# PEER experts: a second group of 16 tokens by gathered rows, 360 tokens instead of 376 through the expert tables

### Which function is being tuned?

```python
# layer_forward, end:  h = h + peer_ffn(rms_norm(h, lp['norm2_g']), lp)     520 tokens (512 prompt + 8 sample), D_MODEL 1024
def peer_ffn(xn, lp):                                   # 8 heads, 128 keys a side, 16384 experts, top 16
    q = (x @ lp['peer_wq']).reshape(N, PEER_HEADS, 2, PEER_DHALF)
    s = jnp.einsum('nhcd,ckd->nhck', q, lp['peer_subkeys'])
    v1, i1 = lax.top_k(s[:, :, 0], PEER_TOPK)
    v2, i2 = lax.top_k(s[:, :, 1], PEER_TOPK)
    cand = (v1[..., :, None] + v2[..., None, :]).reshape(N, PEER_HEADS, PEER_TOPK * PEER_TOPK)
    sc, ci = lax.top_k(cand, PEER_TOPK)
    idx = e1 * N_KEYS + e2                              # e1, e2: the keys that ci names
    gate = jax.nn.softmax(sc, axis=-1)
    hid = jnp.einsum('td,thkd->thk', xb, u_tab[ib])
    hid = jax.nn.gelu(hid, approximate=False) * gb
    return jnp.einsum('thk,thkd->td', hid, v_tab[ib])
```

### What was edited?

`WIDES` groups of `WIDE` tokens take the place of the one group, and there are two. So 376 tokens through the tables become 360, and 144 by rows become 160. The queries' last unit becomes two units. The gathered tiles become 160 in each half of the expert stage, 32 of them with the heads laid over the partitions. In the first half the spread tokens of a group and in the second half its sum stand in one tile, `wide[n]`; `xw` is gone. The second group's turned tokens pass through the PSUM tiles `pH`. The dense gate matrix, the hidden-value scratch and every matmul's moving side through the tables are 360 wide.

```diff
 TQ = SEQ + DEC
 TT = 5
 SPARSE = 128
-WIDE = 16
-DT = TQ - SPARSE - WIDE
-UNITS = [(0, 125), (125, 125), (250, 126), (DT, SPARSE)]
+WIDE, WIDES = 16, 2
+DT = TQ - SPARSE - WIDES * WIDE
+UNITS = [(0, 120), (120, 120), (240, 120), (DT, SPARSE)]
 SLOTS = 10
 RW_HEAD, RW_DIM, RW_PROJ = 64, 512, 1792
 RB = RW_DIM // P
...
-SPREAD = [(0, 120), (120, 120), (240, 104), (344, 32)]
+SPREAD = [(0, 120), (120, 120), (240, 88), (328, 32)]
 TAIL = SPREAD[-1][1]
 TB = 4
...
+    units = lambda h: UN if h < PH else WIDES
     wv = ins["peer_wq"][0].rearrange("(c p) n -> p c n", p=P)
     uv = ins["peer_u"][0].rearrange("(a b) d -> a b d", b=KEYS)
...
-        Sw = s.sb("Sw", [P, 2, KEYS])
-        q16 = s.sb("q16", [P, 2, PH, WIDE])
-        bestw = s.sb("bestw", [P, 1, TOPK])
-        exw = s.sb("exw", [P, 1, 3, TOPK])
-        zw = s.sb("zw", [P, 1])
+        Sw = s.sb("Sw", [P, 2 * WIDES, KEYS])
+        q16 = s.sb("q16", [P, 2, WIDES, PH, WIDE])
+        bestw = s.sb("bestw", [P, WIDES, TOPK])
+        exw = s.sb("exw", [P, WIDES, 3, TOPK])
+        zw = s.sb("zw", [P, WIDES])
         U = [s.sb(f"U{b}", [P, D]) for b in range(2)]
         UT = [s.sb(f"UT{b}", [P, KD, P]) for b in range(2)]
...
-                for e in range(2):
-                    last = nc.tensor.matmul(pS[0:w, 2 * UN + e, :], q16[:, e, :, :].rearrange("p h t -> p (h t)"), kT[:, e, :],
-                                            start=True, stop=True)
+                for n in range(WIDES):
+                    for e in range(2):
+                        last = nc.tensor.matmul(pS[0:w, 2 * UN + 2 * n + e, :], q16[:, e, n, :, :].rearrange("p h t -> p (h t)"),
+                                                kT[:, e, :], start=True, stop=True)
                 last.then_inc(scored, 1)
 
...
-                sc(nc)(q16[:, e, h, :], acc[:, 1, h2 - WIDE:h2], ACT.Copy)
+                sc(nc)(q16[:, e, :, h, :], acc[:, 1, h2 - WIDES * WIDE:h2].rearrange("p (n t) -> p n t", n=WIDES), ACT.Copy)
                 sc(nc)(halves3(qT[:, e:e + 1, :]), acc[:, :, 0:h2], ACT.Copy).then_inc(queried, 1)
 
...
-            pairs(PH // 2, 0, 1)
+            pairs(PH // 2, 0, WIDES)
             look(PH // 2 - 1, 1)
-            look(PH // 2, 0, 1)
+            look(PH // 2, 0, WIDES)
 
         @blk.vector
...
-                for js in ((0, 1), (2, 3)) if h < PH else ((0,),):
+                for js in ((0, 1), (2, 3)) if h < PH else ((0, 1),):
                     top16([(best[:, j, h, :] if h < PH else bestw[:, j, :], ci[:, j, :],
...
             nc.vector.tensor_copy(gate_of[:, own], flat(2))
-            wide = slice(PH * TOPK, PH * TOPK + TOPK)
             chain(nc.vector.tensor_reduce(zw[:, :], exw[:, :, 2, :], AX.X, ALU.add))
             chain(nc.vector.reciprocal(zw[:, :], zw[:, :]))
-            nc.vector.tensor_scalar(gate_of[:, wide], exw[:, 0, 2, :], zw[:, 0:1], None, ALU.mult)
-            chain(nc.vector.scalar_tensor_tensor(out=idf[:, 0:TOPK], in0=exw[:, 0, 0, :], scalar=float(KEYS), in1=exw[:, 0, 1, :],
-                                                 op0=ALU.mult, op1=ALU.add))
-            nc.vector.tensor_copy(rows_of[:, wide], idf[:, 0:TOPK])
+            for n in range(WIDES):
+                wide, here = slice((PH + n) * TOPK, (PH + n + 1) * TOPK), slice(n * TOPK, (n + 1) * TOPK)
+                nc.vector.tensor_scalar(gate_of[:, wide], exw[:, n, 2, :], zw[:, n:n + 1], None, ALU.mult)
+                chain(nc.vector.scalar_tensor_tensor(out=idf[:, here], in0=exw[:, n, 0, :], scalar=float(KEYS), in1=exw[:, n, 1, :],
+                                                     op0=ALU.mult, op1=ALU.add))
+                nc.vector.tensor_copy(rows_of[:, wide], idf[:, here])
 
 
...
     KS = PH * TOPK
-    K = KS + TOPK
+    K = KS + WIDES * TOPK
     assert NB == 2 + 10 * PERIOD and EARLY == 2 * 20
...
+        turn_bank = [pV[0:2], pH]
         bank = lambda q, n: pV[(ND * q.off + n) % 3]
         u_in, v_in, m_in = ([s.sem(f"{n}{b}") for b in range(2)] for n in ("u_in", "v_in", "m_in"))
...
                     pe.wait_ge(x_lo, KD)
+                if not q.after(1):
+                    pe.wait_ge(x_rows, 3 + e)
                 if q.after(1):
                     pe.wait_ge(gated, q.count(2, e - 1))
...
-                        each = yw[:, (4 * b + k) * P:(4 * b + k + 1) * P]
-                        last = nc.tensor.transpose(pV[b][:, k * P:(k + 1) * P], each, c["ident"][:, :])
-                    last.then_inc(x_turned, 1)
+                for n in range(WIDES):
+                    pe.wait_ge(x_each, n + 1)
+                    for b in range(2):
+                        for k in range(4):
+                            each = wide[n][:, (4 * b + k) * P:(4 * b + k + 1) * P]
+                            last = nc.tensor.transpose(turn_bank[n][b][:, k * P:(k + 1) * P], each, c["ident"][:, :])
+                        last.then_inc(x_turned, 1)
                 for st in range(4):
                     turn(pe, Pair(0), st)
                 product_u(pe, Pair(0))
...
-                    act.wait_ge(x_turned, b + 2)
-                    sc(nc)(xw[:, b * 512:(b + 1) * 512], pV[b][:, :], ACT.Copy).then_inc(x_rows, 1)
+                for n in range(WIDES):
+                    for b in range(2):
+                        act.wait_ge(x_turned, 2 * n + b + 2)
+                        sc(nc)(wide[n][:, b * 512:(b + 1) * 512], turn_bank[n][b][:, :], ACT.Copy).then_inc(x_rows, 1)
                 for st in range(4):
...
-            pool.wait_ge(x_turned, 3)
+            pool.wait_ge(x_turned, 2 * WIDES + 1)
...
-            x, y = (pX, pX) if n % K < KS else (xw, yw)
+            x = y = pX if n % K < KS else wide[(n % K - KS) // TOPK]
             if n < K:
                 nc.vector.scalar_tensor_tensor(out=row[n % SLOTS], in0=row[n % SLOTS], scalar=1.0, in1=x[:, :],
                                                op0=ALU.mult, op1=ALU.mult, accum_out=hid[:, n:n + 1]).then_inc(spent, 1)
...
                     dve.wait_ge(own, 2)
-                    nc.vector.memset(pX[:, :], 0.0).then_inc(own, 1)
-                    dve.wait_ge(own, 3)
+                    for total in [pX] + wide:
+                        nc.vector.memset(total[:, :], 0.0).then_inc(own, 1)
+                    dve.wait_ge(own, 3 + WIDES)
                 else:
                     dve.wait_ge(spent, n)
...
-            nc.vector.tensor_copy(yw[:, :].rearrange("p (k h t) -> p k h t", k=KD, h=PH),
-                                  xn[:, :, DT + SPARSE:TQ].unsqueeze(2).to_broadcast([P, KD, PH, WIDE])).then_inc(x_each, 1)
+            for n in range(WIDES):
+                mine = slice(DT + SPARSE + n * WIDE, DT + SPARSE + (n + 1) * WIDE)
+                nc.vector.tensor_copy(wide[n][:, :].rearrange("p (k h t) -> p k h t", k=KD, h=PH),
+                                      xn[:, :, mine].unsqueeze(2).to_broadcast([P, KD, PH, WIDE])).then_inc(x_each, 1)
             for k in range(KD):
                 dve.wait_ge(x_hi, k + 1)
                 nc.vector.tensor_tensor(xl[:, k, :], xn[:, k, 0:DT], xh[:, k, :].bitcast(F32), ALU.subtract).then_inc(x_lo, 1)
             for st in range(4):
                 rest_u(dve, Pair(0), st)
-            dve.wait_ge(x_rows, 2)
-            nc.vector.memset(yw[:, :], 0.0)
+            dve.wait_ge(x_rows, 2 * WIDES)
             for e in range(2):
                 gate(dve, Pair(0), e)
...
 
-STORED = [(0, 112), (112, 112), (224, 112), (336, DT - 336)] + [(DT, SPARSE), (DT + SPARSE, WIDE)]
-
-
-def store_rows(nc, c, acc, ys, yw, outs):
-
-    N, OWN, LAST = len(STORED), len(STORED) - 2, len(STORED) - 1
+STORED = [(0, 120), (120, 120), (240, 120)] + [(DT, SPARSE)] + [(DT + SPARSE + n * WIDE, WIDE) for n in range(WIDES)]
+
...
-                if j == LAST:
+                if j > OWN:
                     pe.wait_ge(heads, 1)
-                    nc.tensor.matmul(pt[n % 4][0:w, :, :], head[:, :], yw[:, 512 * half:512 * half + 512].rearrange("p (q d) -> p q d", q=4),
+                    nc.tensor.matmul(pt[n % 4][0:w, :, :], head[:, :], wide[j - OWN - 1][:, 512 * half:512 * half + 512].rearrange("p (q d) -> p q d", q=4),
                                      start=True, stop=False)
                 for q in range(4):
                     x = acc[:, 4 * half + q, t0:t0 + w]
...
         hscr = nc.dram_tensor("scratch_hidden", (KEYS, EARLY, DT), F32, kind="Internal").ap()
-        rows_of = g.sb("rows_of", [P, PH * TOPK + TOPK], U32)
-        gate_of = g.sb("gate_of", [P, PH * TOPK + TOPK])
+        rows_of = g.sb("rows_of", [P, (PH + WIDES) * TOPK], U32)
+        gate_of = g.sb("gate_of", [P, (PH + WIDES) * TOPK])
         with ExitStack() as inner:
             b = open_in(inner)
             eT = b.sb("eT", [P, 3, DT])
             peer_choose(nc, ins, c, mixed, eT, rows_of, gate_of, hscr)
             peer_spread(nc, ins, c, mixed, eT, scr["gates"], mlast, hscr)
         ys = g.sb("ys", [P, D])
-        yw = g.sb("yw", [P, D])
```

(34 more changed lines are left out.)

### What does the profiler show before the change?

How to read it: one execution, slowest core, us unless ns; L and a number is a source line. 1 busy time by engine, 2 the same in 40 slices (tenths; PEclk the granted TensorE clock), 3 DMA queues, 4 the chain that set the end, 5 groups by cost and what they waited for, 6 DMA issues and landing times. The chain is left out here.

```text
span 2446.5 us, 44380 instructions
## 1 busy us (share of the span) xinstructions
PE 2252.9 (92%) x16806; PEld 1995.6 (82%) x16806; DVE 1645.6 (67%) x3392; ACT 783.2 (32%) x1394; POOL 842.3 (34%) x686
## 2 busy tenths in 40 slices
PE   8998996988698979999899889999999999999998
PEld 8898996765336967776588679999999999999997
DVE  6641764357763427994399457788778688888885
ACT  4232232214222211122377433333333333333321
POOL 3000000000230001322000146776777667777762
PEclk9999998979797989999899989999999999999999
DMA  4232002211773212223249878878887778888871
GB/s 126 61 110 92 4 4 68 78 57 49 222 259 113 81 61 61 70 74 123 77 133 232 206 296 314 313 292 303 328 288 282 270 264 323 332 312 327 330 278 35
DMA packets 256948, 443.43 MB, mean 181 GB/s; under 512 B 81600, under 2 KB 182395, under 8 KB 242076
## 3 DMA queue, kind: packets, MB, share of 16 engines
q1 hardware_dynamic: 206206, 261.41, 33.1%
q0 software_dynamic: 50176, 179.28, 19.4%
q10 hardware_dynamic: 414, 0.69, 0.1%
HBM read 399.02 MB, written 42.30 MB: 180 GB/s over the span
## 5 line engine op out<-in xcount | busy, mean ns | idle before, releaser
L2687 POOL TENSOR_TENSOR experts_VL<-experts_V,experts_VH 128x2048 fp32r<-128x2048 f32 x64 | 298.2, 4660 | 226.5 <-ACT experts_VH L2613 226.2
L2564 PE MATMUL experts_pV<-experts_GH,experts_VH 128*128 128x376 f32 x1024 | 360.3, 352 | 10.3 <-DVE keep_xT L2732 9.3
L2564 PE MATMUL experts_pV<-experts_GH,experts_VL 128*128 128x376 f32 x1024 | 344.0, 336 | 0.0
L2564 PE MATMUL experts_pV<-experts_GL,experts_VH 128*128 128x376 f32 x1024 | 342.9, 335 | 0.0
L2732 DVE TENSOR_TENSOR keep_xT<-experts_pV,keep_xT 128x376 f32<-128x376 f32 x512 | 273.3, 545 | 71.5 <-PE experts_pV L2564 71.2
L2551 PE MATMUL experts_pH<-keep_xl,experts_UH 128*128 128x376 f32 x704 | 236.7, 336 | 0.0
L2551 PE MATMUL experts_pH<-keep_xh,experts_UL 128*128 128x376 f32 x704 | 236.5, 336 | 0.0
L2551 PE MATMUL experts_pH<-keep_xh,experts_UH 128*128 128x376 f32 x704 | 236.2, 336 | 0.0
L2607 ACT ACTIVATE experts_UH<-experts_pU 128x512 fp32r<-128x512 f32 x176 | 105.3, 598 | 323.4 <-PE experts_pU L2539 323.4
L2564 PEld LDWEIGHTS experts_pV<-experts_GH,experts_VH 128*128 128x128 f32 x1024 | 194.9, 190 | 16.9 <-DVE keep_xT L2732 16.5
L2564 PEld LDWEIGHTS experts_pV<-experts_GL,experts_VH 128*128 128x128 f32 x1024 | 195.0, 190 | 0.0
(11 more groups left out here) (473 smaller groups left out, 5188.4 us busy)
## 6 DMA issues: line engine op xcount, KB each, us to landing
experts_V<-in_peer_v SPq DMA_DIRECT2D x64, 1024.0 KB, 6.3
experts_U<-in_peer_u SPq DMA_DIRECT2D x44, 1024.0 KB, 8.7
experts_M<-scratch_gates SPq DMA_DIRECT2D x64, 344.0 KB, 3.1
keep_K<-in_cache_k SPq DMA_DIRECT2D x64, 256.0 KB, 3.9
keep_V<-in_cache_v POOLq DMA_DIRECT2D x64, 256.0 KB, 4.3
front_w<-in_w_in SPq DMA_DIRECT2D x30, 512.0 KB, 3.9
scratch_gates<-spread_M SPq DMA_DIRECT2D x2, 7680.0 KB, 36.7
pick_U<-in_peer_u SPq DMA_DIRECT2D x24, 512.0 KB, 3.7
```

Source lines behind the costliest of these rows:

```text
L2564: last = nc.tensor.matmul(bank(q, n)[:, 0:DT], l, r, start=(t == 0), stop=(t == 5))
L2687: nc.gpsimd.tensor_tensor(VL[q.b][:, :, :], V[q.b][:, :, :], VH[q.b][:, :, :].bitcast(F32), ALU.subtract).then_inc(v_lo, 1)
```

### How fast was the old version?

| | us |
|---|---|
| median of 3 runs | 2448.15 |
| profiled execution, its own time | 2447.86 |
| its span | 2446.5 |
| PE busy | 2252.9 (92%) |
| PEld (weight loads, overlapping PE) | 1995.6 (82%) |
| DVE busy | 1645.6 (67%) |
| ACT busy | 783.2 (32%) |
| POOL busy | 842.3 (34%) |

### Faster or slower?

About level: a run takes 0.42% more time than it did.

The changed kernel takes 2456.11 us against 2447.89 us for the kernel before (medians of 20 runs each), 8.2 us more; the ratio is 1.0042, 95% interval 1.0029 to 1.0056, which is slower by 0.42%, some 10 us. Its profiled execution has a span of 2453.8 us.

The account below looks back on a forecast made before the run. TensorE was taken to set the expert stage's time, with VectorE nearly holding it late in the second half and at spread-head tiles. Terms -35 + 30 - 8 - 4 + 6 + 3 gave -8 us: 2440 us, range 2424 to 2462 us.

Parts of the forecast that it names:

- +30 us for the extra gathered tiles: Expert stage: a second stretch of spread-head tiles, +10 us in each half, plus the denser schedule, +2 and +8 us.
- -3 us ahead of the expert stage: Before the expert products: spread -8 us, early hidden values -4, top 16 unit +6, copies and transposes +3.
- the sum of the expert stage: Expert stage: -35 us from narrower matmuls against +30 us from added tiles, coming out near -5 us.
- A second stretch of such tiles, +10 us in each half: Expert stage: 16 more spread-head tiles in each half cost TensorE another 10 us per half.
- Narrower matmuls, -35 us: Expert stage: 5184 table products go from 376 to 360 columns, 6.8 ns less each, -35 us if nothing else held it.
- The denser schedule, +2 and +8 us: Expert stage: 160 tiles where there were 144, under shorter matmuls, +2 us first half, +8 us second.
- Four steps of the spread fewer: Spread, ahead of the expert stage: four of 94 steps go, each four operations of 345 ns and one more, -8 us.
- narrower early hidden values: Ahead of the expert stage: the early hidden values become narrower, -4 us.
- one more unit of top 16: Exposed end of the choice, ahead of the expert stage: an added unit of top 16 costs +6 us.
- The start of the expert stage: Expert stage's start: copies and transposes of the second group cost +3 us.
- The strongest way to the other side: Second half: VectorE limits, TensorE's gain lost, spread tiles wait on GpSimd; +12 us, 2460 us; slower by over 0.3%: 0.23.

### Why was the prediction wrong?

The forecast was 2440 us, a gain of 8 us, made of -35 us for narrower matmuls, +30 us for the extra gathered tiles and -3 us ahead of the expert stage. The kernel came out slower by 8 us in the medians and some 10 by the ratio, at 2456.11 against 2447.89 us: inside the stated range of 2424 to 2462 us, but on the other side of no change. The step that failed is the sum of the expert stage, -5 us, which measured +24.1. The losses it named are the ones that the runs showed, but all three of its terms were too favourable, by 11, 11 and 7 us, and the terms ahead of the stage, 10 us too unfavourable, hid part of that.

**The main cause of the outcome.** The second group adds 32 VectorE operations with both inputs in SBUF. Such an operation that meets GpSimd's 128x2048 subtraction (4.6 us) waits until it is over, then TensorE runs dry and loses its full clock. Nine of the 64 operations took over 5 us, where it had been four of 32. With every tile on the PSUM operand the changed kernel took 2407.06 us and the kernel before, edited alike, 2418.18 us: without the waits the change gains 11 us. (Both edits leave the sums of the tokens concerned out, so they measure the cost and are no cure.) The waits cost the changed kernel 54.1 us of the expert stage (1005.5 against 951.4 us) and the kernel before 23.1 us (981.4 against 958.3), so the change brought 31 us of them by single traces, and by the ratios of the totals 25 us, with some 10 either way. That is more than the gain. The Trainium skill, "SBUF — State Buffer", section "Who interferes with whom", says that a VectorE instruction with two SBUF inputs contends with a GpSimd instruction that reads SBUF, and that the lock on the shared ports is exclusive and goes by the order of issue. The traces agree: 5.6 us for such a tile beside the subtraction, its end 1.08 us after the subtraction's in each case over 5 us, and never over 1.3 us with one input in PSUM.

**"A second stretch of such tiles, +10 us in each half."** This term was too small. A stretch is the part of a half in which a group's 16 tiles with both inputs in SBUF are handled. From TensorE instructions lost in one window of 35 us, 4.7 us, the forecast put the first stretch at about 10 us in each half and the second at the same again. Measured in the traces, the stretches of the kernel before cost 23 us in the two halves together and the change added 31, as the long waits went from four to nine. The means of 2.1 and 1.7 us a tile in the kernel before hid a few waits of 4.4 us among tiles of 1.2 us, and a wait of that size costs twice: in one such case of the changed kernel TensorE stood still 3.6 us and then ran its matmuls 0.30 us apart instead of 0.164 for about 5 us. The mean granted clock over the two stretches was 0.92 and 0.90, where the shorter ones of before had 0.97 and 0.94; the missing 0.08 of 121.7 us and 0.10 of 107.0 us come to an estimate of 20 us, against 5 us before.

**"Narrower matmuls, -35 us."** In the spacing of the matmuls this is right: unstalled ones came 171.5 ns apart at 376 columns and 164.4 ns at 360, and 5184 of them at 7.0 ns less make 36 us. Without collisions and at 144 tiles TensorE's busy time in the stage fell from 954 to 922 us. The stage itself became only 22.4 us shorter with the SBUF tiles of one group in place and 23.6 us without any (958.3 to 934.7). The likely reason, not isolated by a run, is that VectorE's tiles do not shrink with the columns: in the stage of 958.3 us TensorE was idle 4 us, in that of 934.7 us it was idle 12. The forecast charged part of this to the denser schedule, but not that it takes back some 10 us even where no tile is added.

**"The denser schedule, +2 and +8 us."** Too small: 16 more tiles in each half cost 17 us of the stage with all operands in PSUM (951.4 against 934.7 us), most of it in the second half. In 345 us there TensorE did 2102 instructions with 144 tiles and 2035 with 160, in 350 us of the first half 2199 and 2179. By the totals it is VectorE's time: with all tiles gathered but 16 in each half cut to 64 of 1024 elements, the kernel took 2391.25 us, and with those tiles absent 2391.75 us (intervals of 7 to 8 us either way). The stage in the trace still had 7.7 us more in the first of the two, so a share of the gathers stays open. With the waits, the second group's tiles cost 48 us of the stage where the forecast had +30.

**The expert stage's sum.** With the parts as single traces give them: -23.6 for the columns, +16.7 for the plain tiles, +31.0 for the waits, +24.1 us, where the forecast had -5.

**Ahead of the stage.** Four steps of the spread fewer gave -8.4 us, as forecast (-8), and the narrower early hidden values -4.6 us (-4). The +6 us for one more unit of top 16 were wrong: VectorE's part of the choice took 4.7 us longer (232.9 and 237.6 us from the first query matmul), but it ends near 1135 us and VectorE then waits for ScalarE's exponential, which stands in the queue behind the hidden-value blocks. That wait was 61.4 us and is now 52.3 us; the unit fits in it. (Group of waits of the kernel after, VectorE.)

```profile
DVE pick_z L2233 <- ACT pick_exw L2131: 52.3, 1, 52.3
```

The start of the expert stage did not become longer (78.8 against 79.3 us), where +3 had been set down. So it is -13.5 us ahead of the stage instead of -3, and 2.4 us more at the store of the rows, which the forecast had not named.

**The strongest way to the other side** was said to be VectorE as the limit of the second half, with each spread tile waiting out a GpSimd operation, 2460 us. That is close to what happened, but it stood as the unlikely case. TensorE's gain in the second half was indeed lost: between the stretches of such tiles it took 172 ns of the stage for an instruction, against 168 before, where the first half went from 165 to 160. The waits came for a part of the tiles: nine of 64 took over 5 us. The maxima of 5.6 us in the kernel before told that such waits were there, and the means did not.

### What carries over to other kernels?

Before work is moved onto VectorE beside a busy GpSimd, ask where its two inputs lie: here one operand in PSUM instead of SBUF was worth 49 us of the changed kernel's time, some five times what the change moved the total, though in runs that left the groups' sums out. Price a moved operation by its longest case and by what waits behind it, TensorE's clock included, not by its mean. Cutting the blocking operation into halves helped little here, as more such operations stood in line and each half stopped another one: two tiles took 6.78 us instead of 7.56, and the kernel 2450.71 instead of 2456.11 us (ratios 1.0032 and 1.0042 to the kernel before, not to be told apart).

### What did the runs show of the hardware that was not expected?

A 5.57 us VectorE operation was enough to stop TensorE for 3.6 us and to leave it at its lower clock level for about 5 us after. The blocked side was not always VectorE: the GpSimd subtraction beside that tile took 5.41 us, where its median in the kernel with all tiles in PSUM is 4.62 and its maximum 4.645 us. It had started at 1793.50 us, after a tile with both inputs in SBUF (1793.27 to 1794.49 us) and before the one that was blocked, which fits GpSimd, there the second of the two, waiting in its turn. The distance between matmuls fell by 7.0 ns for 16 columns (171.5 to 164.4); the Trainium skill, "TensorE: Matmul & The Clock Gate", section "Back-to-back issue gap", gives N/2.4 + 2.5 ns for an isolated matmul at the full clock. By it the estimate is 6.7 ns less for 16 columns, and 152.5 ns at 360; the trace has a distance 12 ns longer than that.
